# Sparse-attention layer on eight cores: weights cast in DRAM earlier, a third key/value buffer, and a top-256 search on 768 candidates

### What is the reference?

```python
    u = h @ w_in[l]
    q, k, v, iq, ik, iw, ca, cg = jnp.split(u, split_pts, axis=-1)
...
def block(i):                      # 128 queries, S = 8192 keys, 8 indexer heads of width 64
    rel = jax.nn.relu(jnp.einsum('bthd,bsd->bths', iq_b, ik_f) * (IDX_DIM ** -0.5))
    score = jnp.einsum('bths,bth->bts', rel, iw_b)
    score = jnp.where(admissible[None], score, -jnp.inf)
    _, idx = lax.top_k(score, top_k)                       # top_k = 256
    ...
    logits = jnp.einsum('bthd,btkhd->bthk', q_b, k_sel).astype(jnp.float32) * (dh ** -0.5)
    p = jax.nn.softmax(logits, axis=-1).astype(v.dtype)
    return jnp.einsum('bthk,btkhd->bthd', p, v_sel)
...
    mixed = jnp.concatenate([rms_norm(attn, g_out_attn[l]), rms_norm(conv, g_out_conv[l])], axis=-1)
    x = x + gt1 * (mixed @ w_out[l])
    h2 = rms_norm(x, g_norm2[l]) * (1.0 + sc2) + sh2
    f = jnp.square(jax.nn.relu(h2 @ w_ff1[l])) @ w_ff2[l]
    x = x + gt2 * f
```

### What does the change do?

Three things change. In the own-tile stage GpSimd issues 20 DRAM-to-DRAM transfers, one per step, that cast the three weight matrices to bf16 copies; the later loads into on-chip memory read these copies. K and V get three buffers each instead of two; the room comes from single buffers for two small tiles of the attention output and a shared scratch tile. For slots with 6 groups or more, VectorE first takes the 8 largest of each of 96 interleaved segments of the score row; the 12 passes then run on these 768 candidates, followed by one counting pass over the whole row and the exact repair. The normalisation of the attention output of slot n-2 moves from behind the first pass to behind the 25th segment in those slots. The order of the turns is unchanged.

```diff
+    wo_scr = scr("wo_scr", [D, D])
+    w1_scr = scr("w1_scr", [D, 4 * D])
+    w2_scr = scr("w2_scr", [4 * D, D])
...
+        casts = [(w_out, wo_scr, k, 2) for k in range(0, 8, 2)] + [(w_ff1, w1_scr, k, 1) for k in range(8)] + [(w_ff2, w2_scr, k, 4) for k in range(0, 32, 4)]
...
+                for src, dst, k, m in casts[s:s + 1]:
+                    pool.dma_start(out=dst[k * 128:(k + m) * 128, :], in_=src[k * 128:(k + m) * 128, :]).then_inc(w_cast, 16)
...
-        sjunk = sb(p3, "sjunk", [128, 480], BF16)
+        sjunk = sb(p3, "sjunk", [128, 512], BF16)
...
-        iota8 = sb(p3, "iota8", [128, 8], F32)
+        ramps = sb(p3, "ramps", [128, 2, 8], F32)
+        cand = sb(p3, "cand", [128, 768], F32)
+        csel = sb(p3, "csel", [128, 768], BF16)
...
-        KT3 = ring(p3, "KT3_", 2, [128, 4, 512], BF16)
-        V3 = ring(p3, "V3_", 2, [128, 4, 520], BF16)
+        NKV = 3
+        KT3 = ring(p3, "KT3_", NKV, [128, 4, 512], BF16)
+        V3 = ring(p3, "V3_", NKV, [128, 4, 520], BF16)
...
-        ajunk = sb(p3, "ajunk", [128, 512], BF16)
...
-        ab = ring(p3, "ab", 2, [128, 512], BF16)
-        mixa = ring(p3, "mixa", 2, [128, 4, 128], BF16)
+        ab = sb(p3, "ab", [128, 512], BF16)
+        mixa = sb(p3, "mixa", [128, 4, 128], BF16)
...
+        NG_CAND, NSEG = 6, 96
+        NCST = 2 + 1 + 1 + 16 + 1
...
+            w_pool.wait_ge(w_cast, 16 * len(casts))
...
-                    pool.dma_start(out=W1k[k], in_=w_ff1[k * 128:(k + 1) * 128, :]).then_inc(w_ld1, 16)
+                    pool.dma_start(out=W1k[k], in_=w1_scr[k * 128:(k + 1) * 128, :]).then_inc(w_ld1, 16)
...
         def kv_load(k):
             n_, g_ = glist[k]
-            if k >= 2:
-                pn, pg = glist[k - 2]
+            if k >= NKV:
+                pn, pg = glist[k - NKV]
                 w_sp.wait_ge(a_con, con_of(("a", pn, 4 * pg + 3)))
-            sp.dma_start(out=KT3[k % 2][:], in_=KT_scr[g_]).then_inc(a_K[k % 2], 16)
-            sp.dma_start(out=V3[k % 2][:], in_=V_scr[g_]).then_inc(a_V[k % 2], 16)
+            sp.dma_start(out=KT3[k % NKV][:], in_=KT_scr[g_]).then_inc(a_K[k % NKV], 16)
+            sp.dma_start(out=V3[k % NKV][:], in_=V_scr[g_]).then_inc(a_V[k % NKV], 16)
...
-                    w_act.wait_ge(a_mst[n % 2], 16 * (n // 2))
-                    act.activation(out=mixa[n % 2][:], in_=PPh[2 * (t % 2)][:, 0:512].rearrange("p (k t) -> p k t", k=4), func=AF.Copy).then_inc(a_ev, 1)
+                    if n >= 1:
+                        w_act.wait_ge(a_mst[(n - 1) % 2], 16 * ((n - 1) // 2 + 1))
+                    act.activation(out=mixa[:], in_=PPh[2 * (t % 2)][:, 0:512].rearrange("p (k t) -> p k t", k=4), func=AF.Copy).then_inc(a_ev, 1)
...
-                w_pool.wait_ge(a_fill, fill_of(("x", n - 2, 0)))
-            pool.tensor_scalar(out=ab[n % 2][:], in0=attn[n % 2][:], scalar1=t[:, 1:2], scalar2=None, op0=OP.mult).then_inc(a_rs, 1)
+            if n >= 1:
+                w_pool.wait_ge(a_fill, fill_of(("x", n - 1, 0)))
+            pool.tensor_scalar(out=ab[:], in0=attn[n % 2][:], scalar1=t[:, 1:2], scalar2=None, op0=OP.mult).then_inc(a_rs, 1)
...
+        def dve_passes(n, src, nk, target):
+            b, P, c = n % 2, npass[n], bs[0]
+            t, ct, sw = thr[b], cntk[b], swid[b]
             for k in range(P):
                 w_dve.wait_ge(a_bs, c)
-                dve.tensor_scalar(out=junk8[:, 0:nk], in0=sc[:, 0:nk], scalar1=t[:, k:k + 1], scalar2=0.0, op0=OP.is_ge, op1=OP.add,
+                dve.tensor_scalar(out=junk8[:, 0:nk], in0=src, scalar1=t[:, k:k + 1], scalar2=0.0, op0=OP.is_ge, op1=OP.add,
                                   accum_out=ct[:, k:k + 1]).then_inc(a_bs, 1)
...
-                if k == 0 and n >= 2:
+                if k == 0 and n >= 2 and ngs[n] < NG_CAND:
                     dve_final_a(n - 2)
...
+        def dve_eight_below(sel, src, nk, ramp):
+            npc = (nk + 4095) // 4096
+            c = bs[0]
             for pc in range(npc):
                 c0, c1 = pc * 4096, min(nk, (pc + 1) * 4096)
                 w_dve.wait_ge(a_bs, c)
-                dve.tensor_tensor(out=mk[:, 0:c1 - c0], in0=Mall[b][:, c0:c1], in1=sc[:, c0:c1], op=OP.add).then_inc(a_bs, 1)
+                dve.scalar_tensor_tensor(out=mk[:, 0:c1 - c0], in0=sel[:, c0:c1], scalar=NEG, in1=src[:, c0:c1], op0=OP.mult, op1=OP.add).then_inc(a_bs, 1)
                 w_dve.wait_ge(a_bs, c + 1)
                 dve.max(out=t16[:, pc * 8:(pc + 1) * 8], in_=mk[:, 0:c1 - c0]).then_inc(a_bs, 1)
...
+        def dve_search(n):
+            nk = ngs[n] * 512
+            b = n % 2
+            sc = score[b]
+            w_dve.wait_ge(a_scA, gbase[n + 1] - (n + 1))
+            w_dve.wait_ge(a_scD, n + 1)
+            w_dve.wait_ge(a_m, n)
+            w_dve.wait_ge(a_const, NCST)
+            w_dve.wait_ge(a_t0, n + 1)
+            if ngs[n] >= NG_CAND:
+                for p in range(NSEG):
+                    dve.max(out=cand[:, p * 8:(p + 1) * 8], in_=sc[:, p:nk:NSEG]).then_inc(a_bs, 1)
+                    if p == NSEG // 4 and n >= 2:
+                        dve_final_a(n - 2)
+                bs[0] += NSEG
+                dve_passes(n, cand[:], NSEG * 8, 248.5)
+                w_dve.wait_ge(a_bs, bs[0])
+                dve.tensor_scalar(out=csel[:], in0=cand[:], scalar1=srs[:, 2:3], scalar2=None, op0=OP.is_ge).then_inc(a_bs, 1)
+                bs[0] += 1
+                dve_eight_below(csel, cand, NSEG * 8, ramps[:, 1, :])
+                if n >= 2:
+                    w_dve.wait_ge(a_fill, fill_of(last_a(n - 2)))
+                dve.tensor_copy(srs[:, 6:7], srs[:, 4:5]).then_inc(a_bs, 1)
+                dve.tensor_scalar(out=Mall[b][:, 0:nk], in0=sc[:, 0:nk], scalar1=srs[:, 4:5], scalar2=0.0, op0=OP.is_ge, op1=OP.add,
+                                  accum_out=srs[:, 1:2]).then_inc(a_bs, 1)
+                w_dve.wait_ge(a_bs, bs[0] + 2)
+                dve.tensor_scalar(out=srs[:, 3:4], in0=srs[:, 1:2], scalar1=248.0, scalar2=-1.0, op0=OP.max, op1=OP.mult).then_inc(a_bs, 1)
+                dve.tensor_scalar(out=srs[:, 7:8], in0=srs[:, 1:2], scalar1=255.5, scalar2=srs[:, 6:7], op0=OP.is_gt, op1=OP.mult).then_inc(a_bs, 1)
+                bs[0] += 4
+                dve_eight_below(Mall[b], sc, nk, ramps[:, 0, :])
+                dve.tensor_tensor(out=srs[:, 4:5], in0=srs[:, 4:5], in1=srs[:, 7:8], op=OP.add).then_inc(a_bs, 1)
+                bs[0] += 1
+            else:
+                dve_passes(n, sc[:, 0:nk], nk, 255.5)
+                w_dve.wait_ge(a_bs, bs[0])
+                if n >= 2:
+                    w_dve.wait_ge(a_fill, fill_of(last_a(n - 2)))
+                dve.tensor_scalar(out=Mall[b][:, 0:nk], in0=sc[:, 0:nk], scalar1=srs[:, 2:3], scalar2=None, op0=OP.is_ge).then_inc(a_bs, 1)
+                bs[0] += 1
+                dve_eight_below(Mall[b], sc, nk, ramps[:, 0, :])
+            w_dve.wait_ge(a_bs, bs[0])
             dve.tensor_scalar(out=srs[:, 5:6], in0=srs[:, 4:5], scalar1=-1.0e29, scalar2=ovr_sb[:, n:n + 1], op0=OP.max, op1=OP.min).then_inc(a_bs, 1)
-            w_dve.wait_ge(a_bs, c + 2)
-            c += 2
-            assert c == bs_base[n + 1], (n, c, bs_base[n + 1])
+            bs[0] += 1
+            w_dve.wait_ge(a_bs, bs[0])
             dve.tensor_scalar(out=Mall[b][:, 0:nk], in0=sc[:, 0:nk], scalar1=srs[:, 5:6], scalar2=-30000.0, op0=OP.is_lt, op1=OP.mult).then_inc(a_m, 1)
```

More of the change, by code:

```diff
@@ L602, in build_nc @@
         mixc = ring(own, "mixc", 2, [128, 4, 128], BF16)
+        w_cast = sem("mixer_weights_cast")
         o_const = sem("own_const_loaded")
@@ L1022, in build_nc @@
         a_q = [sem("qT_loaded%d" % i) for i in range(2)]
-        a_K = [sem("K_loaded%d" % i) for i in range(2)]
-        a_V = [sem("V_loaded%d" % i) for i in range(2)]
+        a_K = [sem("K_loaded%d" % i) for i in range(NKV)]
+        a_V = [sem("V_loaded%d" % i) for i in range(NKV)]
         a_dgw = sem("head_weights_made")
@@ L1048, in build_nc @@
         glist = [(n, g) for n in range(NSLOT) for g in range(ngs[n])]
-        npc_of = [(ngs[n] * 512 + 4095) // 4096 for n in range(NSLOT)]
         npass = [14 if ngs[n] == 1 else NPASS for n in range(NSLOT)]
-        bs_steps = [3 * npass[n] - 2 + 7 + 2 * npc_of[n] + (1 if npc_of[n] == 2 else 0) + 2 for n in range(NSLOT)]
-        bs_base = [sum(bs_steps[:n]) for n in range(NSLOT + 1)]
+        bs = [0]
+        NG_CAND, NSEG = 6, 96
+        NCST = 2 + 1 + 1 + 16 + 1
         ss_steps = [0 if ngs[n] == 1 else 7 for n in range(NSLOT)]
@@ L1140, in pool_weights @@
                     wait_place(Wo_free[k])
-                    pool.dma_start(out=Wok[k], in_=w_out[k * 128:(k + 1) * 128, :]).then_inc(w_ldo, 16)
+                    pool.dma_start(out=Wok[k], in_=wo_scr[k * 128:(k + 1) * 128, :]).then_inc(w_ldo, 16)
             for k in range(8):
@@ L1148, in pool_weights @@
                     wait_place(W2_free[f])
```

(55 more changed lines are left out.)

### Where does the old version spend its time?

How to read it: one execution, slowest core, us unless ns; L and a number is a source line. 1 busy time by engine, 2 the same in 40 slices (tenths; PEclk the granted TensorE clock), 3 DMA queues, 4 the chain that set the end, 5 groups by cost and what they waited for, 6 DMA issues and landing times. The chain is left out here.

```text
span 2941.4 us, 64940 instructions; the slowest of 8 cores (2922.7 to 2941.4 us)
## 1 busy us (share of the span) xinstructions
PE 2343.5 (80%) x23997; PEld 1378.6 (47%) x24304; DVE 1778.9 (60%) x2150; ACT 1697.4 (58%) x2357; POOL 820.5 (28%) x1326
## 2 busy tenths in 40 slices
PE   2699994888855678888888877878775569999999
PEld 1455552667751233333334444434443346666666
DVE  0166665234444899999999999879896322222221
ACT  3467763234346788889898878878775322222211
POOL 0167765234464221210102111021132112222222
PEclk9799996898987899999999999999998689999999
DMA  6667633011011222222223334354458621111110
GB/s 217 185 188 202 195 116 102 30 45 37 18 36 36 71 67 95 93 93 102 102 98 117 118 124 140 134 145 131 153 165 183 156 59 42 37 37 37 37 37 23
DMA packets 93957, 294.31 MB, mean 100 GB/s; under 512 B 11344, under 2 KB 23632, under 8 KB 91472
## 3 DMA queue, kind: packets, MB, share of 16 engines
q1 hardware_dynamic: 82576, 262.87, 25.9%
q0 software_dynamic: 11072, 27.27, 5.7%
HBM read 283.67 MB, written 33.69 MB: 108 GB/s over the span
## 5 line engine op out<-in xcount | busy, mean ns | idle before, releaser
L1406 DVE TENSOR_SCALAR_CACHE_REDUCE junk<-score,thr 128x512 uint8<-128x512 f32 (+15 forms) x194 | 912.5, 4703 | 28.9 <-POOL thr L1329 4.6
L1301 ACT ACTIVATE E<-pp 128x1024 bf16<-128x1024 f32 x544 | 557.7, 1027 | 265.2 <-PE pp L1218 252.0
L1299 ACT ACTIVATE E<-pp 128x1024 bf16<-128x1024 f32 x544 | 545.1, 1031 | 19.1 <-PE pp L1202 18.9
L1211 PE MATMUL pp<-qT,KT 64*128 64x128 bf16 x2176 | 218.6, 222 | 173.9 <-DMA KT<-KT_scr 80.8
L1236 PE MATMUL pp<-E,dgw 128*128 128x512 bf16 x1008 | 325.1, 399 | 16.0 <-issue 9.9
L1211 PEld LDWEIGHTS pp<-qT,KT 64*128 64x128 bf16 x2176 | 131.7, 96 | 325.3 <-issue 318.0
L1248 PEld LDWEIGHTS pp<-V,E 128*128 128x128 bf16 x4352 | 197.7, 100 | 157.5 <-issue 81.8
L1558 PE MATMUL pp<-x1T,score 128*128 128x128 bf16 x4096 | 238.6, 221 | 34.5 <-ACT rr L1597 34.5
L1337 POOL TENSOR_SCALAR sst<-sst 128x2 f32<-128x2 f32 x15 | 10.7, 711 | 897.2 <-ACT sjunk L1279 897.2
L1201 PE MATMUL pp<-IKT,iqT 64*128 64x512 bf16 x544 | 213.3, 392 | 53.5 <-ACT E L1299 26.3
L1558 PEld LDWEIGHTS pp<-x1T,score 128*128 128x128 bf16 x4096 | 235.1, 99 | 40.4 <-issue 36.7
(11 more groups left out here) (232 smaller groups left out, 4067.1 us busy)
## 6 DMA issues: line engine op xcount, KB each, us to landing
V<-V_scr SPq DMA_DIRECT2D x136, 520.0 KB, 4.8
KT<-KT_scr SPq DMA_DIRECT2D x136, 512.0 KB, 3.7
xt<-xb SPq DMA_DIRECT2D x64, 512.0 KB, 5.5
stw<-w_in SPq DMA_DIRECT2D x8, 1572.0 KB, 8.1
V_scr<-Vg SPq DMA_DIRECT2D x16, 520.0 KB, 3.0
wa<-w_ada SPq DMA_DIRECT2D x2, 4096.0 KB, 28.1
wab<-w_ada POOLq DMA_DIRECT2D x4, 2048.0 KB, 23.5
KT_scr<-KTg SPq DMA_DIRECT2D x16, 512.0 KB, 3.1
```

The costliest lines, as they stand in the source:

```text
L1211: pe.matmul(bank[:, j * 128:(j + 1) * 128], lhsT=kt_t[0:64, j, kt * 128:(kt + 1) * 128], rhs=q_t[0:64, j, :], start=(j == 0), stop=False, ...
L1299: act.activation(out=E[t % NE][:], in_=TP[t % 2][:], func=AF.Relu).then_inc(a_ev, 1)
L1301: act.activation(out=E[t % NE][:], in_=TP[t % 2][:], func=AF.Exp, scale=0.125).then_inc(a_ev, 1)
L1406: dve.tensor_scalar(out=junk8[:, 0:nk], in0=sc[:, 0:nk], scalar1=t[:, k:k + 1], scalar2=0.0, op0=OP.is_ge, op1=OP.add, accum_out=ct[:, k:k ...
```

### How long did it take before?

| stretch or row | what the page or the trace has |
|---|---|
| profiled execution | 2942.94 us, span 2941.4 us |
| whole span | PE 80%, ScalarE 58%, VectorE 60%, GpSimd 28% busy |
| own-tile stage, 740 to 800 us | PE 49.81 of 60 us, GpSimd 27.31, DMA share 0.06 |
| attention stage, about 900 to 2350 us | see the rows below |
| last stage, 2350 us to the end | PE 528.28 of 592 us |
| search pass over 8192 scores | 12 passes, 8745 ns each |
| search pass over 1024 scores | 12 passes, 1278 ns each |
| max-of-8 over 1536 scores | 1762 ns |
| W1 rows to the score buffers, 1 MB of bf16 each | 8 transfers, median 11.8 us |
| W2 rows to the mask buffers, 256 KB each | 16 transfers, median 15.3 us |
| K of one group, 512 KB | 136 transfers, median 3.7 us |
| granted clock | 0.926 to 0.934 of full speed by core, median of each die 0.929 |

### Faster or slower?

The kernel now needs 1.3% less time.

The changed kernel takes 0.9867 of the time of the kernel before, 95% interval 0.9854 to 0.9879. Its runs took 2900.09 to 2909.84 us, median 2901.06 us, against 2941.86 and 2942.49 us; the two other runs of before, at 3050 us and over, were disturbed, and all comparisons leave such runs out. The forecast was 2893 us, in a range of 2845 to 2940 us. The profiled execution took 2909.84 us.

The account below looks back on a forecast made before the run. Three engines were taken as nearly full in mid-attention, with TensorE's waits, mostly for K, deciding. Terms 10 + 30 + 10 + 7 - 7 = 50 us off 2942.9 us gave 2893 us, range 2845 to 2940 us.

Parts of the forecast that it names:

- An engine counts by who waits for it: Middle of attention: VectorE, 95.83 of 100 us busy, counts only through waits for it; search credited with about 10 us.
- The search itself: Attention, search over 8192 scores: estimated from the listed passes at 40 us in place of 105.
- K and V transfers: Attention: the larger term; TensorE waited 80.8 us for K, 43.0 us of it between 2200 and 2350 us.
- the clock: Attention, 2200 to 2350 us: starved TensorE is granted a clock of only 0.78; gives some 10 us back.
- late waits for K: Attention, 2200 to 2350 us: third buffer and half the weight bytes remove about 30 of 43 us.
- the others: Other 38 us of waits for K, many at step starts behind a query load: 7 us taken off.
- one term: Attention, late waits for K: a third buffer and half the weight bytes together remove about 30 us.
- The casts' price: Own-tile stage, DMA share 0.06: issue on GpSimd and slower input loads cost about 7 us.
- The strongest way to the other side: Own-tile stage: casts delay input loads 3 us in each of 20 steps, 60 us; only 40 saved, about 2963 us.

### Why the total was near and three of its terms were not

The measured gain is 1.3%: the changed kernel took 0.9867 of the time before, 2901 us against 2942 us. The forecast was 50 us, 1.7%. In the stages (medians of the eight cores) attention shrank by 79.4 us, from 1476.3 to 1396.9 us, and the own-tile stage grew by 36.2 us, from 422.2 to 458.4 us. The forecast had 57 and 7 us. That the total came near is luck: attention gave 22 us more than forecast, the own-tile stage took 29 us more, and the last stage, forecast unchanged, 3 us (568.8 to 572.0 us). The main cause of the gain is that TensorE waits less for K and for VectorE in attention (all its waits there, in the mean of the cores, are 60.2 us shorter); the main cause of its smallness is a burst of weight casts at the start of the own-tile stage (40.5 us).

**An engine counts by who waits for it: right in kind, undersized.** VectorE was busy 95.83 of 100 us in the middle of attention before, and nobody waited for its masks except in three small slots, so I gave the search only 10 us, half of TensorE's 20.8 us wait for the attention output's normalisation. That wait fell by 17 us. With the search as the only change attention lost 17.8 us; with the whole-row search put back into the changed kernel it grew by 31.5 us, of which the normalisation's wait was 15.4 us, the waits for K 9.6 us and longer busy time of the same matmuls 9.5 us. So in the stage the search is worth more than the wait put down to VectorE. That its worth grows once K arrives in time rests on single executions: the kernel times, 0.9902 of before for the search alone and 0.9948 against 0.9867 with the whole-row search back, do not show it. The change also starts the normalisation earlier in the search (5.4 us after its start in the largest slot, 9.4 us before), and no run separates that from the shorter search.

The search itself was priced too low: 40 us in place of 105 us in the largest slot. From its first segment to the end of the counting pass it took 55.0 us (1580.7 to 1635.7 us), 1.4 us of them the normalisation in between. TensorE's waits for masks did not fall, 21.7 us before and 27.1 us after, as all of them lie in small slots, whose search is unchanged.

**K and V transfers: right, and near in size; the clock misplaced.** The forecast was 30 us from late waits for K, 7 us from the others and 10 us from the clock. On the slowest cores the waits for K after 2200 us fell from 43.0 to 10.0 us and the earlier ones from 37.8 to 30.6 us; in the median core all of them fell by 45.4 us, 78.8 to 33.4. Summed over attention, as means of the eight cores, TensorE's listed waits fell by 60.2 us (299.0 to 238.8) and its busy time by 18.3 us (1169.5 to 1151.2); together 78.5 of the 79.3 us by which the mean stage time fell (1477.1 to 1397.8). The shorter busy time goes with the granted clock, 0.925 of full speed before and 0.948 after. I had put the clock's gain near 2300 us only. From 2200 us to the end of attention, 171 us before and 130 us after, the trace has 1113 matmuls in either kernel, busy 90.86 us at a clock of 0.77 before and 88.54 us at 0.85 after: 2.3 us. Most of the 18.3 us came earlier, as between 1900 and 2000 us, where the clock was 0.93 before, with TensorE busy 80.92 us, and 0.97 after, at 87.82 us busy.

**Buffer and casts do partly the same work.** I counted them in one term and was right not to add them. On top of the new search the third buffer alone saved 50.0 us of attention, the casts alone 34.0 us, both 61.6 us. With the buffer in place the casts give attention 11.6 us.

**The casts' price: the step that failed.** The prediction put them at about 7 us, because the DMA share in that stage was 0.06. They cost 40.5 us there: without them, all else as changed, the stage took 417.9 us, and the kernel took 0.9801 of the time before (0.9725 to 0.9877). The share had been read late in the stage, from 740 to 800 us; from 464 to 885 us it was 0.14, in the first 96 us of that 0.24. But even the right average would not have given the price, as the middle of the stage shows: the same casts ten steps later raised the share from 0.11 to 0.50 between 622 and 879 us and cost 3.2 us. What counts is who waits. GpSimd waits for nothing in its first three steps, had issued seven casts by 492 us and ten by 532 us; the DMA share was 1.01 between 500 and 520 us, where it had been 0.27, and an input tile took 27.4 us (median of the ten loaded by 533 us) to land where it had taken 4.2. The pipeline was only filling: TensorE was busy 1.39 of these 20 us, 13.86 before. ScalarE waited 63.9 us for the tiles (11.9 us before) and TensorE 54.0 us for what ScalarE makes of them (29.7 us before). TensorE also waited 20.2 us, 5.1 before, for a result of VectorE that stood behind one which needed ScalarE, and ScalarE's next piece of work was a tile that had not landed. These two increases, 24.3 and 15.1 us, are as much as the stage grew on that core (427.1 to 465.6 us).

Input loads are issued by SyncE and casts by GpSimd. The Trainium skill, "DMA: Bandwidth & Descriptors", section "Issuing engines are not separate DMA queues", says that transfers of all issuing engines run on the same 16 DMA engines and interleave. By that rule casts of one engine can hold up loads of another, and the trace agrees: 27.4 us in place of 4.2 us.

**The strongest way to the other side** was a hold-up of 3 us in each of twenty steps, 60 us in all. The loss was real but smaller and not spread so: it lay in the first few loads. Moving the casts shows it. With the same twenty casts ten steps later the own-tile stage took 421.1 us, attention 1395.3 us and the kernel 0.9776 of the time before, 0.9 percentage points better than the change. With eighteen steps' delay they bunched at the stage's end, ScalarE waited 33.6 us for a store and TensorE 30.5 us for the next stage's first load, and the stage took 473.7 us.

What stays open: how the clock's share divides between the search and the transfers, which no run separates; why the wait for K fell by another 9.6 us with the new search; and whether a burst in the middle of the stage, or spaced casts at its start, would cost anything, as no run has either.

### What carries over to other kernels?

Background transfers cost by what they stand in front of: the same twenty casts cost the stage 40.5 us at its start and 3.2 us in its middle. Look at the first and last steps of a stage, where a pipeline fills or drains, its issuing engine runs ahead and each single load is waited for; put them in the steady middle, paced by the work. And when two parts of a change relieve the same wait, test each with the other in place: here the third buffer and the casts saved 50.0 and 34.0 us of attention alone and 61.6 us together. The waits put down to a nearly full engine need not be all that it is worth: 15.4 us of wait stood against 31.5 us of stage time.

### What did the runs show of the hardware?

Casting from DRAM to DRAM filled the DMA engines at fewer bytes than plain loads into on-chip memory. The GB/s of the rows seem to count a cast by its bf16 result. Sixteen casts of 1 MB, issued 6 to 27 us apart, raised the DMA share from 0.11 to 0.50 and the rate from 33 to 97 GB/s between 622 and 879 us (with the casts ten steps later, against no casts). That is 64 GB/s at a share of 0.39, an estimated 164 GB/s if they filled the engines; in the burst 123 GB/s moved at 1.01. Between 1400 and 1500 us of the kernel before, where nearly all bytes are loads of K and V, 100 GB/s moved at 0.28, an estimated 357 GB/s for full engines. A cast of 1 MB of bf16 landed in 8.2 to 13.2 us when spaced so, and in 15.8 to 30.5 us in the burst.

The short instructions of the search cost a fixed part and a price for the stride. A max-of-8 over every 96th score took 0.195 us for 32 scores and 0.299 us for 85: about 2.0 ns per score and 0.13 us fixed. Over adjoining scores it took 0.961 us for 768 and 4.427 us for 4096: 1.04 ns per score and 0.16 us fixed. Issued one behind the other they overlap: 71 of those over 85 or 86 scores took 14.65 us, 0.21 us each.
